# A hybrid decoder layer: every fourth residual of the first expert weights moves from VectorE to GpSimd

**Profile.** How to read it: one execution, slowest core, us unless ns; L and a number is a source line. 1 busy time by engine, 2 the same in 40 slices (tenths; PEclk the granted TensorE clock), 3 DMA queues, 4 the chain that set the end, 5 groups by cost and what they waited for, 6 DMA issues and landing times.

```text
span 1046.3 us, 17447 instructions
## 1 busy us (share of the span) xinstructions
PE 1021.2 (98%) x6508; PEld 897.1 (86%) x6508; DVE 741.7 (71%) x1797; ACT 432.1 (41%) x763; POOL 106.8 (10%) x210
## 2 busy tenths in 40 slices
PE   7999998999999999999999999999999999999996
PEld 2468874799999999999999999988888888888885
DVE  1166433569889969999999985566666667666667
ACT  1245432123444565555555544443433434334341
POOL 1000000000300043333333310000000000000000
PEclk9999988999999999999999999999999999999998
DMA  9732200385455544444444445657555555565551
GB/s 331 301 140 122 81 21 1 112 300 213 151 183 188 184 163 142 142 142 138 140 139 137 139 152 185 223 184 240 187 197 195 189 198 191 192 199 189 196 181 41
DMA packets 48755, 176.52 MB, mean 169 GB/s; under 512 B 5136, under 2 KB 6176, under 8 KB 47520
## 3 DMA queue, kind: packets, MB, share of 16 engines
q1 hardware_dynamic: 48272, 173.82, 48.1%
q0 software_dynamic: 400, 1.58, 0.5%
HBM read 174.33 MB, written 1.05 MB: 168 GB/s over the span
## 4 chain that ended last, share of the span: by engine, by line
PE 96%; DVE 2%; DMA 1%; ACT 0%; SPq 0%; issue 0%; DVEq 0%
PE ps L464 94%; PE ps L636 1%; DMA arena<-in_w_tok 1%; DVE xs L1662 0%; DVE xs L1656 0%; DVE arena L1650 0%; DVE xs L1647 0%; SPq L358 0%; ACT arena L968 0%; PE ps L676 0%; PE ps L703 0%; PE ps L536 0%; PE ps L525 0%; DVE slab L1355 0%; SPq L359 0%
## 5 line engine op out<-in xcount | busy, mean ns | idle before, releaser
L464 PE MATMUL ps<-x1hl,hi 128*128 128x256 f32 x2216 | 377.7, 285 | 0.0
L464 PEld LDWEIGHTS ps<-x1hl,hi 128*128 128x128 f32 x2216 | 327.3, 192 | 0.0
L464 PE MATMUL ps<-hi,ahl 128*128 128x512 f32 x992 | 265.3, 389 | 0.0
L1099 ACT CAST hi<-slab 128x1024 fp32r<-128x1024 f32 x128 | 135.0, 1055 | 204.8 <-PE ps L464 204.6
L464 PEld LDWEIGHTS ps<-hi,ahl 128*128 128x128 f32 x992 | 186.2, 188 | 38.5
L464 PE MATMUL ps<-x1hl,lo 128*128 128x256 f32 x688 | 194.6, 283 | 0.0
L1612 DVE TENSOR_TENSOR lo<-slab,hi 128x1024 fp32r<-128x1024 f32 x128 | 155.9, 1218 | 0.0
L464 PE MATMUL ps<-lo,ahl 128*128 128x512 f32 x496 | 152.7, 389 | 0.0
L464 PEld LDWEIGHTS ps<-x1hl,lo 128*128 128x128 f32 x688 | 131.7, 191 | 0.0
L1389 DVE TENSOR_TENSOR lo<-slab,hi 128x1024 fp32r<-128x1024 f32 x86 | 106.1, 1233 | 16.3 <-ACT hi L987 16.2
L464 PE MATMUL ps<-arena 128*128 128x128 f32 (+6 forms) x800 | 110.4, 293 | 2.9 <-ACT arena L968 1.6
(11 more groups left out here) (200 smaller groups left out, 825.5 us busy)
## 6 DMA issues: line engine op xcount, KB each, us to landing
slab<-in_pv SPq DMA_DIRECT2D x128, 512.0 KB, 4.2
slab<-in_uT SPq DMA_DIRECT2D x107, 512.0 KB, 3.2
arena<-in_wq SPq DMA_DIRECT2D x32, 512.0 KB, 4.8
ahl_raw<-in_uT SPq DMA_DIRECT2D x21, 512.0 KB, 3.1
arena<-in_w_tok SPq DMA_DIRECT2D x2, 2048.0 KB, 16.8
arena<-in_w_out SPq DMA_DIRECT2D x1, 4096.0 KB, 13.4
arena<-in_w_tok SPq DMA_DIRECT2D x4, 512.0 KB, 8.4
arena<-in_w_tok SPq DMA_DIRECT2D x1, 1792.0 KB, 19.0
```

The costliest lines, as they stand in the source:

```text
L464: return nc.tensor.matmul(o, lhsT, rhs, start=start, stop=stop, skip_group_check=True)
L1099: nc.scalar.copy(hi[:, v_hi_slot(c), :], raw[:, v_slot(c), :]).then_inc(v_hi, 1)
```

**Starting point.**

| | before |
|---|---|
| median of three runs | 1048.59 us |
| the profiled execution | 1048.38 us, span 1046.3 us |
| TensorE busy | 1021.2 us (98%) |
| VectorE busy | 741.7 us (71%) |
| ScalarE busy | 432.1 us (41%) |
| GpSimd busy | 106.8 us (10%) |
| subtraction for first weights on VectorE, 128x1024 | 1.2 us each |

**Computes.**

```python
def peer(x, w_query, sub_keys_1, sub_keys_2, expert_u, expert_v):
    ...                       # top-16 search: 128 experts of 16384 for each token, with gates
    def chunk(c):
        ...
        u = expert_u[ec]
        a = jax.nn.gelu(jnp.einsum('cd,ced->ce', xc, u).astype(jnp.float32), approximate=False)
        return jnp.einsum('ce,ced->cd', (gc * a).astype(x.dtype), expert_v[ec])
```

**Modification.** The blocks 43, 47, ..., 127 (22 of 128) get their low part from GpSimd. GpSimd does this after the one-hots of the group with the same number, or, from block 107 on, one after another; VectorE skips these blocks. TensorE waits for a semaphore of GpSimd's for them, and for the smaller count of VectorE's for the others.

```diff
+POOL_LOW = [c for c in range(N0 + 2, 128) if c % 4 == 3]
...
+            def u_rest(c):
+                pool.wait_ge(u_hi, c + 1)
+                nc.gpsimd.tensor_tensor(u_rest_of(c), u_raw(c), hi[:, c % UH, :].bitcast(F32), ALU.subtract).then_inc(u_lo2, 1)
...
             for g in range(2, GN):
                 onehots(g)
+                if N0 + g in POOL_LOW:
+                    u_rest(N0 + g)
+            for c in POOL_LOW:
+                if c >= N0 + GN:
+                    u_rest(c)
...
             def expert_in(c):
-                pe.wait_ge(u_lo, c + 1)
+                if c in POOL_LOW:
+                    pe.wait_ge(u_lo2, POOL_LOW.index(c) + 1)
+                else:
+                    pe.wait_ge(u_lo, c + 1 - sum(p < c for p in POOL_LOW))
...
                     c = filled[0]
+                    filled[0] += 1
+                    if c in POOL_LOW:
+                        continue
                     dve.wait_ge(u_hi, c + 1)
                     v.tensor_tensor(u_rest_of(c), u_raw(c), hi[:, c % UH, :].bitcast(F32), ALU.subtract).then_inc(u_lo, 1)
-                    filled[0] += 1
```

More of the change, by code:

```diff
@@ L310, in peer_layer_kernel @@
         u_hi, u_lo, v_hi, v_lo = sem("u_hi"), sem("u_lo"), sem("v_hi"), sem("v_lo")
+        u_lo2 = sem("u_lo2")
         pe_h, gelu_done, pre_gated, gated = sem("pe_h"), sem("gelu_done"), sem("pre_gated"), sem("gated")
```

**Outcome.** The kernel now needs 1.8% more time.

The changed kernel took 1067.55 us in the median of four runs (1066.21 to 1069.92), against 1048.37 us for the kernel before, also in the median of four: a ratio of 1.018 (1.0156 to 1.0204), or 19.2 us more.

What follows compares the result with a forecast made beforehand. The prediction took a full TensorE to bound the gated stretch, with VectorE's saved 1.25 us off the path and GpSimd in time; the terms summed to zero, giving 1048.4 us, range 1046.5 to 1052.0 us.

Steps and rivals of the forecast that it cites:

- no wait on TensorE moves: Gated turns of 3.77 us: TensorE is full, so no wait ends earlier or later; sum zero, 0.80 for within 0.3%.
- some 6 us for a subtraction: Gated turns: GpSimd ends its one-hots at 568.34 us and its block is read at about 574.3 us.
- relief of VectorE gains nothing: Every fourth gated turn: 1.25 us taken from VectorE is not on the path; chance of faster 0.05.
- GpSimd's time: GpSimd's subtraction of 1,024 elements: estimated 3.7 us, at about 3.45 ns an element from its own rows.
- The way named as the strongest to the slower side: Two inputs cost GpSimd 7.2 us; TensorE waits about 1.2 us in 22 blocks, about 1075 us; chance of slower 0.15.

**Why the prediction was wrong.**

**The step that failed: that no wait on TensorE moves, because VectorE's other instructions keep their length beside GpSimd's.** The prediction said that in the turns in which TensorE also builds the gate matrix it is full, that VectorE is in time, that GpSimd has some 6 us for a subtraction, and that therefore no wait on TensorE moves. It asked only whether GpSimd would be late, and left the subtractions that stay on VectorE at 1.25 us without a reason. Beside GpSimd's subtraction of 2.39 us one of them took 3.47 us. The slack before TensorE's use of it was about 1 us: before the change it ended at 565.79 us, and the 24 products of its block began at 566.81 us:

```profile
564.54 1.25 DVE L1389 TENSOR_TENSOR lo<-slab,hi 128x1024 fp32r<-128x1024 f32 x1
...
566.81 0.48 PE L464 MATMUL ps<-x1hl,hi 128*128 128x256 f32 x2
```

So 2.22 us of delay lengthened that turn from 3.77 to 5.04 us. That happened 15 times, 15 x 1.27 = 19.05 us, and the kernel became 19.2 us slower.

**The cause, as the runs show it: VectorE's subtraction could not proceed while GpSimd's ran, both on tiles in SBUF (the on-chip memory), and it came 2.22 us late to a TensorE that had about 1 us to spare.** With the same GpSimd subtractions started only after VectorE's own subtraction, the kernel took 1049.85 us, the same as before within the noise (ratio 1.0002, 0.9985 to 1.0020): VectorE's subtraction was back at 1.21 us, and what GpSimd blocked in its place were instructions that make one-hot rows for the gate matrix, which had room to wait. With GpSimd reading other tiles, the time was 1068.6 us and the blocked subtraction 3.47 us again, so it is not the shared tile. With a copy of 1.04 us in place of the subtraction, VectorE's subtraction took 2.10 us, within the slack, and the time was 1048.49 us. The Trainium skill, on the page "SBUF — State Buffer", section "SBUF: two separate sides", states such a lock: VectorE and GpSimd share a port pair that is "an exclusive lock, not a bandwidth split", and a VectorE operation with two SBUF inputs meets it against a GpSimd operation that reads SBUF. The trace agrees with that rule: 2.22 us of waiting against 2.39 us of GpSimd work. The runs show the blocking; that the port pair is its place rests on the page.

**The sign stood in the trace before.** Where TensorE begins to build the gate matrix, GpSimd's pair of one-hot instructions met a subtraction of VectorE's twice; the timeline of the kernel before:

```profile
382.59 2.23 POOL L445 TENSOR_SCALAR slab<-slab,n 128x128 f32<-128x128 f32 x2 [4.17 <-PE ps L464]
383.14 1.22 DVE L1389 TENSOR_TENSOR lo<-slab,hi 128x1024 fp32r<-128x1024 f32 x1
...
386.36 2.23 POOL L445 TENSOR_SCALAR slab<-slab,n 128x128 f32<-128x128 f32 x2 [1.39 <-PE ps L464]
386.90 1.22 DVE L1389 TENSOR_TENSOR lo<-slab,hi 128x1024 fp32r<-128x1024 f32 x1
```

The pair took 2.23 us there and 1.18 us in the turns where it met none. GpSimd was the loser then, and nothing waited for it.

**That relief of VectorE gains nothing was right.** With no subtraction at all for the 22 blocks, where TensorE read the high part again in place of the low part, the time was 1048.62 us (ratio 0.9998, 0.9982 to 1.0015), although VectorE's busy time in a gated stretch of 25 us fell from 23.78 to 21.40 us.

**GpSimd's time was mis-sized, without harm.** The estimate was 3.7 us, from one-hot instructions of 128 elements; the subtraction took 2.39 us. In the Trainium skill, "GPSIMD Engine Reference", section "3.1 Elementwise — side-by-side cycle accounting", an addition of two float32 inputs of 2,048 elements took 1.96 times as long on GpSimd as on VectorE. The trace, with a subtraction of 1,024 elements, agrees: 2.390 against 1.226 us, 1.95 times.

**The way named as the strongest to the slower side was another one.** It had TensorE wait for GpSimd's low part, at 7.2 us a subtraction and about 1075 us in all. In the trace TensorE waits for no instruction of GpSimd's. The 1.2 us of waiting a block that it used is near the measured 1.27 us by chance.

**The six late blocks (107, 111, ..., 127) cost nothing that the trace shows.** Once the gate matrix is built TensorE stayed full, 419 products in 50 us. There GpSimd starts when ScalarE's cast is done, in the slot that VectorE's skipped subtraction would have had, so it meets no subtraction of VectorE's. It meets a multiplication by gates, which took 0.78 us in place of 0.43 us, and no product waited for that.

**What to carry to other kernels.**

Before work is moved from VectorE to GpSimd, look at what VectorE will run in those very microseconds, and at how soon another engine needs that: the price here was the delay beyond that slack, even though GpSimd itself had time to spare. If the move must be made, start it right behind the urgent VectorE instruction, so that it blocks what can wait; and compare the longest with the median duration of GpSimd's and VectorE's instructions in the trace before, as a collision can show there first.

**What the runs showed of the hardware beyond that.**

Instructions of VectorE's that read only one tile were blocked as well: with GpSimd's subtraction moved behind VectorE's, a group of three one-hot instructions (128x128, float32, SBUF to SBUF) took 2.93 us in place of 0.85 us. And the start times in the records did not tell which engine would wait: in all 15 turns VectorE's record began no later than GpSimd's and at most 0.01 us before it (564.97 and 564.98 us in the turn shown), and it was VectorE that waited 2.22 us.
